# Forget sums of the first attention: selector matmuls on TensorE, or broadcast rows added by VectorE; and a reordered opening

## The diff under test

The selector matmuls go. The forget sums are stored once to a buffer in device memory, and each head's row is fetched from there into all 128 partitions, through a ring of six. VectorE adds this row to the scores with the sign turned and takes the running minimum in one instruction, writing into the tile of probabilities; the exponential reads from there, and the score bank is free once that instruction is done. In the opening x's first quarter is asked for ahead of the first weights, the orders on VectorE and ScalarE change, and the statistic's hook moves from tile 24 to tile 17 and the row's from tile 32 to tile 24.

```diff
             A_v = sb(c, "A_v", [128, 4, 1024])
-            A_c3 = sb(c, "A_c3", [128, S], BF16)
-            A_sel = sb(c, "A_sel", [128, 16, 128], BF16)
             A_cw = ring(c, "A_cw", 4, [16, S])
             A_onr = sb(c, "A_onr", [16, S])
-            A_cmid = sb(c, "A_cmid", [16, S], BF16)
+            A_cb = ring(c, "A_cb", 6, [128, S])
             A_P = ring(c, "A_P", 6, [128, S])
...
                         q.wait_ge(*free[b])
-                        free[b] = s_top[pre, j.n] if pre == "B" else s_exp[pre, j.n]
+                        free[b] = s_exp[pre, j.n] if pre == "E" else s_top[pre, j.n]
                         for w in spec["ready"](u, j):
...
                     lambda m: s_step["forget", 0] if m == 24 else s_ev["ain", m],
-                    {24: [xstat("mix0")], 32: [row("mix0")]})
+                    {17: [xstat("mix0")], 24: [row("mix0")]})
             project_rows(ST["av"], xhalf, lambda k: s_xlo["mix0", k], lambda ci, tb: s_aev["av", ci, tb])
 
             def A_ready(u, j):
-                return [s_ev["ain", u.p], s_ev["ain", 8 + u.p], s_step["forget", "c"], d_sel["sel"], d_idb["idb"],
-                        d_mk["mk"], d_id["id"]]
+                return [s_ev["ain", u.p], s_ev["ain", 8 + u.p], d_idb["idb"], d_mk["mk"], d_id["id"]]
 
             attention("A", A_units, dict(
                 P=A_P, PT=A_PT, before=nothing, among=nothing, to=in_order, ready=A_ready, vready=s_aev["av", 1, 3],
                 q=lambda u, j, s: A_q[64 * j.par:64 * j.par + 64, u.p, 128 * s["qb"]:128 * s["qb"] + 128],
                 k=lambda u, j, s: A_k[64 * j.par:64 * j.par + 64, u.p, 0:s["n"]],
-                more=lambda j, s: [(s["n"] - 128, 128, identb[:, :], maskb[:, 0, :]),
-                                   (0, s["n"], A_sel[:, j.h, :], A_c3[:, 0:s["n"]])],
+                more=lambda j, s: [(s["n"] - 128, 128, identb[:, :], maskb[:, 0, :])],
                 v=lambda u, j, kb: A_v[:, kb, 64 * j.h:64 * j.h + 64],
...
                             sc = bank(pre, "score", j.n)[:, s["c0"]:s["c0"] + s["n"]]
-                            if pre == "B":
-                                q.wait_ge(*spec["biased"](u))
+                            if pre != "E":
+                                q.wait_ge(*spec["biased"](u, j))
                                 i = e.tensor_tensor_reduce(
...
             e.tensor_tensor(line[:, 0:1], col("gq1"), col("gk1"), ALU.mult).then_inc(*s_ones("gqk"))
-            lo(0)
-            xlo("mix0", 0, "mix0")
-            xlo("mix0", 1, "mix0")
-            lo(1)
-            for k in range(2, 8):
-                xlo("mix0", k, "mix0")
-            lo(2)
-            for k in range(1, 8):
+
+            def add_first(k):
                 q.wait_ge(*s_psq["mix0", k])
                 if k > 1:
                     q.wait_ge(*s_acc["mix0", k - 1])
                 e.tensor_tensor(qsum[:, :], qsum[:, :], first_squares[k - 1][:, :], ALU.add).then_inc(*s_acc(("mix0", k)))
+
+            for k in range(8):
+                xlo("mix0", k, "mix0")
+                if k < 2:
+                    lo(k)
+                elif k > 2:
+                    add_first(k - 2)
+                if k == 3:
+                    lo(2)
+            add_first(6)
+            add_first(7)
+            lo(3)
             factors("mix0", rc("mix0"))
+            lo(4)
 
...
                 q.wait_ge(*s_zero["A"])
-                done(e.tensor_tensor_scan(s2[:, :], A_onr[:, :], z[:, :], 0.0, ALU.mult, ALU.add), 4)
-                done(e.tensor_copy(A_c3[0:16, :], s2[:, :]), 5)
-                done(e.tensor_tensor(s3[:, :], s2[:, :], A_c3[0:16, :], ALU.subtract), 6)
-                done(e.tensor_copy(A_cmid[:, :], s3[:, :]), 7)
-                done(e.tensor_copy(A_c3[32:48, :], A_cmid[:, :]), 8)
-                done(e.tensor_tensor(s3[:, :], s3[:, :], A_cmid[:, :], ALU.subtract), 9)
-                done(e.tensor_copy(A_c3[64:80, :], s3[:, :]), "c")
+                done(e.tensor_tensor_scan(s2[:, :], A_onr[:, :], z[:, :], 0.0, ALU.mult, ALU.add), "c")
 
...
             over(ST["av"], lambda g: None)
-            attention("A", A_units, dict(P=A_P, st=A_st, before=nothing, among=nothing, out=out_split("A")))
+            attention("A", A_units, dict(P=A_P, st=A_st, before=nothing, among=nothing, out=out_split("A"),
+                                         bias=lambda u, j, s: A_cb[j.h % 6][:, 0:s["n"]],
+                                         biased=lambda u, j: d_cb[j.h % 6]["cb", j.h]))
             out_projection(ST["aout"], "ffn0", "ffn0", lambda m: d_x[m // 2]["x"])
...
             attention("B", B_units, dict(P=B_P, PT=B_PT, st=B_st, before=nothing, among=B_among, keep=B_keep, bias=B_bias_of,
-                                         biased=lambda u: d_bias[min(u.g, 1)]["bias", u.p], out=B_out))
+                                         biased=lambda u, j: d_bias[min(u.g, 1)]["bias", u.p], out=B_out))
 
...
                             q.wait_ge(*s_turn[pre, j.n - 6])
-                        of = p if pre == "B" else bank(pre, "score", j.n)
+                        of = bank(pre, "score", j.n) if pre == "E" else p
                         for si, s in enumerate(j.segs):
                             c = slice(s["c0"], s["c0"] + s["n"])
-                            scale = E_factor("q", s["qb"], j.h) if pre == "E" else -1.0 if pre == "B" else 1.0
+                            scale = E_factor("q", s["qb"], j.h) if pre == "E" else -1.0
                             i = e.activation(p[:, c], of[:, c], ACT.Exp, bias=top[:, si:si + 1],
...
 
-            hi(0)
             for k in range(8):
                 xhi("mix0", k, "mix0", d_x[k // 2]["x"])
-                if k in (1, 3):
-                    hi(1 + k // 2)
-            hi(3)
+                if k < 2:
+                    hi(k)
+                elif k == 3:
+                    hi(2)
+            hi(4)
             xnorm("mix0")
...
                 e.tensor_tensor(out[:, :], x[:, k, :], x[:, k, :], ALU.mult).then_inc(*s_psq(("mix0", k)))
-            load(A_sel[:, :, :].bitcast(U16), a["sel"], d_sel, "sel")
-            e.memset(A_c3[:, :], 0.0)
             e.memset(A_onr[:, :], 1.0).then_inc(*s_zero("A"))
+
+            q.wait_ge(*s_step["forget", "c"])
+            load(a["csum"], A_cw[2][:, :], d_csum, "csum")
+            q.wait_ge(*d_csum["csum"])
+            for h in range(16):
+                if h >= 6:
+                    q.wait_ge(*s_top["A", A_units[3 * ((h - 6) // 2) + 2].jobs[-1].n])
+                load(A_cb[h % 6][:, :], a["csum"][h:h + 1, :].broadcast_to([128, S]), d_cb[h % 6], ("cb", h))
 
...
             for i in range(4):
+                e.dma_start(x[:, 2 * i:2 * i + 2, :], a["xT"][:, 2 * i:2 * i + 2, :]).then_inc(*d_x[i]("x"))
                 if i < NRAW:
                     load(i)
-                e.dma_start(x[:, 2 * i:2 * i + 2, :], a["xT"][:, 2 * i:2 * i + 2, :]).then_inc(*d_x[i]("x"))
             for c in range(NRAW, NCH):
...
             for n, v in arrays.items()}
+    args["csum"] = nc.dram_tensor("csum", (16, S), F32, kind="Internal").ap()
     args["out"] = nc.dram_tensor("out_0", (128, 8, S), F32, kind="ExternalOutput").ap()
```

More of the change, by code:

```diff
@@ L388, in build @@
         d_w = [sem(f"d_w{i}", 16) for i in range(NRAW)]
-        d_sel = sem("d_sel", 16)
+        d_csum, d_cb = sem("d_csum", 16), [sem(f"d_cb{i}", 16) for i in range(6)]
         d_bias = [sem(f"d_bias{g}", 16) for g in range(2)]
@@ L2096, in host_consts @@
     o["maskb"] = bits(m)
[L2097 to L2101, removed]
     slopes = np.exp2(-8.0 * np.arange(1, 25) / 24).astype(f).reshape(3, 8)
```

## The program it belongs to

```python
def rms_norm(x, g):
    xf = x.astype(jnp.float32)
    y = xf * lax.rsqrt(jnp.mean(xf * xf, axis=-1, keepdims=True) + RMS_EPS)
    return (y * g.astype(jnp.float32)).astype(x.dtype)

def forgetting_attention(q, k, v, log_f):        # 16 heads of 64
    ...
    c = jnp.cumsum(log_f.astype(jnp.float32), axis=1).transpose(0, 2, 1)
    outs = []
    for i in range(S // Q_BLOCK):                # Q_BLOCK = 128
        ...
        s = jnp.einsum("bqhd,bkhd->bhqk", q[:, q0:q1], k[:, :q1]).astype(jnp.float32) * scale
        s = s + c[:, :, q0:q1, None] - c[:, :, None, :q1]
        causal = jnp.arange(q0, q1)[:, None] >= jnp.arange(q1)[None, :]
        p = jax.nn.softmax(jnp.where(causal, s, -jnp.inf), axis=-1)
        outs.append(jnp.einsum("bhqk,bkhd->bqhd", p.astype(v.dtype), v[:, :q1]))
    return jnp.concatenate(outs, axis=1)
```

## Baseline

| what | value |
|---|---|
| measured time, median of three | 2708.5 us |
| profiled execution, own time / span | 2709.89 us / 2708.1 us |
| TensorE busy, share of the span | 2648.1 us, 98% |
| VectorE / ScalarE / GpSimd busy | 1363.4 / 969.0 / 110.1 us |
| TensorE's share of the chain that ended last | 93% |
| stretch 190 to 210 us (attention): TensorE, VectorE, ScalarE busy | 19.89, 13.97, 14.71 of 20 us |
| stretch 0 to 20 us (opening): TensorE, VectorE, ScalarE, GpSimd busy | 9.88, 12.87, 11.92, 13.73 of 20 us |
| stretch 20 to 60 us: TensorE busy, granted clock | 33.86 of 40 us, 0.91 |
| first projection matmul starts | 9.72 us |
| VectorE's seven additions of squares | 21.95 to 27.42 us |
| statistic's hook / row's hook on TensorE | 28.57 / 39.15 us |
| VectorE's maxima over 256 scores (16 of them, mean of one) | 415 ns |
| last forget function of ScalarE | 46.01 us, 0.72 us long |

### One profiled run, no edit

How to read it: one execution, slowest core, us unless ns; L and a number is a source line. 1 busy time by engine, 2 the same in 40 slices (tenths; PEclk the granted TensorE clock), 3 DMA queues, 4 the chain that set the end, 5 groups by cost and what they waited for, 6 DMA issues and landing times.

```text
span 2708.1 us, 31159 instructions
## 1 busy us (share of the span) xinstructions
PE 2648.1 (98%) x12622; PEld 2151.2 (79%) x12630; DVE 1363.4 (50%) x2065; ACT 969.0 (36%) x1532; POOL 110.1 (4%) x110
## 2 busy tenths in 40 slices
PE   7999999999999999999998999999999999999999
PEld 6866888888788778888775788888888688888887
DVE  5445674664433777366557454344452155544342
ACT  3155442343215654244444433223313233422231
POOL 2000000000000000000013000000020400000000
PEclk9999999999999999999998999999999999999999
DMA  4301223233222122323220133323233022223232
GB/s 146 101 32 32 94 94 101 94 101 102 94 94 70 40 86 94 101 94 109 91 86 32 40 101 94 101 94 101 91 111 110 8 92 92 97 94 101 93 97 90
DMA packets 65232, 236.59 MB, mean 87 GB/s; under 512 B 7360, under 2 KB 7488, under 8 KB 64960
## 3 DMA queue, kind: packets, MB, share of 16 engines
q1 hardware_dynamic: 63648, 229.38, 26.0%
q0 software_dynamic: 1440, 5.21, 0.6%
HBM read 232.46 MB, written 2.10 MB: 87 GB/s over the span
## 4 chain that ended last, share of the span: by engine, by line
PE 93%; DVE 3%; ACT 3%; issue 1%; DMA 0%; another core or an unknown queue 0%; SPq 0%; DVEq 0%; ACTq 0%
PE ps L427 28%; PE ps L429 28%; PE ps L428 28%; PE ps L534 2%; PE ps L573 1%; PE ps L812 1%; PE ps L554 1%; PE ps L799 1%; PE ps L540 1%; PE ps L506 0%; ACT m_E_P L1651 0%; ACT m_B_P L1651 0%; DVE m_wsp L850 0%; PE ps L492 0%; PE ps L678 0%
## 5 line engine op out<-in xcount | busy, mean ns | idle before, releaser
L427 PE MATMUL ps<-m_xs,m_wsp 128*128 128x512 f32 x2232 | 879.5, 394 | 20.8 <-DVE m_xs L861 10.9
L429 PE MATMUL ps<-m_xs,m_wsp 128*128 128x512 f32 x2232 | 871.5, 390 | 0.0
L428 PE MATMUL ps<-m_xs,m_wsp 128*128 128x512 f32 x2232 | 871.1, 390 | 0.0
L1548 ACT ACTIVATE m_wsp<-m_raw 128x1024 fp32r<-128x1024 f32 x429 | 447.5, 1055 | 804.7 <-PE ps L429 770.8
L850 DVE TENSOR_TENSOR m_wsp<-m_raw,m_wsp 128x1024 fp32r<-128x1024 f32 x429 | 521.4, 1230 | 208.7 <-ACT m_wsp L1548 208.5
L427 PEld LDWEIGHTS ps<-m_xs,m_wsp 128*128 128x128 f32 x2232 | 420.8, 189 | 114.5 <-issue 18.4
L428 PEld LDWEIGHTS ps<-m_xs,m_wsp 128*128 128x128 f32 x2232 | 421.2, 189 | 89.3 <-issue 3.1
L429 PEld LDWEIGHTS ps<-m_xs,m_wsp 128*128 128x128 f32 x2232 | 420.6, 188 | 88.8
L900 DVE TENSOR_TENSOR m_x<-m_x,ps 128x512 f32<-128x512 f32 x104 | 71.1, 687 | 317.5 <-PE ps L429 317.5
L427 PE MATMUL ps<-m_wsp,m_xs 128*128 128x512 f32 x320 | 125.9, 393 | 0.0
L429 PE MATMUL ps<-m_wsp,m_xs 128*128 128x512 f32 x320 | 125.7, 393 | 0.0
(11 more groups left out here) (293 smaller groups left out, 3222.5 us busy)
## 6 DMA issues: line engine op xcount, KB each, us to landing
m_raw<-in_w SPq DMA_DIRECT2D x429, 512.0 KB, 3.3
m_x<-in_xT SPq DMA_DIRECT2D x4, 512.0 KB, 8.8
m_B_bias<-in_biasB POOLq DMA_DIRECT2D x8, 256.0 KB, 3.2
out<-m_x SPq DMA_DIRECT2D x8, 256.0 KB, 2.2
m_O_D<-in_decay POOLq DMA_DIRECT2D x1, 1024.0 KB, 5.1
m_A_sel<-in_sel POOLq DMA_DIRECT2D x1, 512.0 KB, 3.8
m_O_cs<-in_ropeo POOLq DMA_DIRECT2D x1, 512.0 KB, 4.0
m_E_wt<-in_gmw POOLq DMA_DIRECT2D x1, 256.0 KB, 3.1
```

The lines of the kernel that those rows point to most:

```text
L427: e.matmul(out, lh, rh, start=first, stop=False)
L428: e.matmul(out, lh, rl, start=False, stop=False)
L429: return e.matmul(out, ll, rh, start=False, stop=final)
L1548: e.activation(wsp[n % NSP][:, 0, :], raw[n % NRAW][:, :], ACT.Copy).then_inc(*s_hi(n))
```

## Expected

The prediction took TensorE, busy for 98% of the span, to bound the kernel. From 2708.5 us it took 5.8 us for the attention and 4.5 us for the opening, giving 2698.2 us, range 2693.5 to 2703.5.

## On the chip

Run time stayed within half a per cent, down by 0.42%.

The changed kernel takes 2698.26 us, the median of five runs (2695.98 to 2699.5), against 2708.5 us before. The ratio is 0.9958, with a 95% interval of 0.9944 to 0.9973: 10.2 us less by the medians, and the interval is clear of no change.

A forecast was written before the change was run, and what follows sets the result against it.

The forecast's parts named there:

- TensorE sets the pace, so only its queue and its waits count: Whole kernel: TensorE is busy for 98% of the span, so only shortening its queue or its waits gains time.
- The selector matmuls are worth 8.5 us: First attention: dropping the matmuls that add forget sums, 16 heads times 1280 columns at 2.4 a nanosecond, frees 8.5 us.
- A third of that goes into waits, so 5.8 us are gained: First attention: the maximum-to-copies chain grows 0.2 us, TensorE arrives 0.3 us sooner; a third of 8.5 us lost, 5.8 gained.
- The broadcast loads hide: First attention: loads of the forget-sum rows run some three pairs of heads ahead, so they hide.
- The opening gains 4.5 us net: Opening: two TensorE waits on VectorE, 6.1 us, go; 1.6 us of new waits are charged; net 4.5 us gained.
- 1.6 us of new waits: Opening: added squares delay x's last tile on VectorE while the statistic is due after 17 tiles, not 24; costs 1.6 us.
- Low parts ahead of the factors remove both waits: Opening: computing the weights' low parts before the norm's factors removes both TensorE waits on VectorE, 6.1 us.
- Fetching x first trades places with the weights: Opening transfers: fetching x first only trades places with the weights; no gain was counted.

## Review

### Why the prediction was right on the sum, and wrong in the size of two terms

The prediction was 2698.2 us, 5.8 us from the attention and 4.5 us from the opening; measured were 2698.26 us. The total is right; two of its terms were not, and their errors cancelled. The kernel got faster because TensorE has less to do and less to wait for, in three places: 5.1 us by the end of the projections, from two waits on VectorE (6.1 us) that became one (2.5 us) and from less time at the lower clock; 3.9 us in the attention, from 8.5 us of selector matmuls left out; and 1.2 us at a later norm.

- **TensorE sets the pace, so only its queue and its waits count.** Right for the opening. In the attention it was nearly so: with the selectors in place a pair of heads took 10.31 us, and without them and without waits (ScalarE's copies put ahead of its exponentials) it takes 9.10 us, where 10.31 - 1.07 gives 9.24. Some 0.14 us a pair were waits even before.
- **The selector matmuls are worth 8.5 us.** Right as work freed: 0.16 us for 384 columns. The Trainium skill, "TensorE: Matmul & The Clock Gate", section "Back-to-back issue gap", gives columns / 2.4 + 2.5 ns for an isolated matmul at full clock, which would be an estimate of 162 ns; the trace of the kernel before agrees, with 0.16 us between the starts of two matmuls.
- **A third of that goes into waits, so 5.8 us are gained.** This is the first term that was mis-sized: in the attention's stretch 3.86 us came, and 4.7 us and not 2.8 went into waits. The mechanism named was the right one: maximum, exponential and copy of the transposes follow each other on VectorE and ScalarE and hold the weighted sums. The third was a guess, though, that the prediction's own numbers did not give. It had the chain 0.2 us longer and TensorE 0.3 us earlier at one unit of each pair of heads; 0.5 us over eight pairs is 4.0 us. The traces have 0.36 us of new waits at that unit, and 0.26 us at the unit ahead of it, which the prediction did not look at. Most of this is not the longer instructions: with the forget sums left out and the old, shorter instructions back, the stretch was 82.84 us against 83.91, so the lengthening costs 1.1 us. The other 3.6 us are the chain as it stood before the change, which the selector matmuls had hidden.
- **The main cause of the attention's small gain is ScalarE's order.** In each step its exponentials, which wait for VectorE, stand ahead of copies of the transposes that are already due (in the changed kernel the transposes end at 204.21 us and their copies start at 204.81, behind the last exponential), and TensorE's weighted sums wait for the copies. With only these two turned round, the pair went from 9.86 to 9.10 us and the kernel from 2698.26 us (0.9958 of before) to 2691.86 us (0.9928), with all else of the change kept; 6.5 us of it lie in the attention.
- **The broadcast loads hide.** Right: pairs with and without loads under way took 9.86 us alike.
- **The opening gains 4.5 us net.** Near, by two errors that cancel; this is the second mis-sized term. The prediction took off the two waits on the low parts of weights (6.1 us), which did go, and charged 1.6 us of new waits. The new wait, on a low part of x, was 2.53 us, 0.9 us more. Against that the cost of the lower clock behind a wait was put at nothing, and it gave 1.7 us back: some 3.4 us of full-speed time were lost behind the two old waits and 1.7 us behind the new one. 6.1 - 2.5 + 1.7 is 5.3 us; the trace has 5.50 us from the first matmul to the copy of v's second half, of which a later first matmul takes 0.37 us.
- **Low parts ahead of the factors remove both waits.** They did, together with the earlier hooks. By itself this is worth nothing: with the hooks put back to 24 and 32 tiles and the low parts left early, TensorE waited 3.34 us for the next chunk behind ScalarE's forget functions, and the kernel took 2703.28 us, 148.87 us from the first matmul to the copy of v against 148.07 before, some 1.7 us of it by the lower clock behind that wait, which lasted longer than before. With the hooks moved alone that stretch was 145.44 us: both waits were gone, but the statistic waited 3.50 us for the squares, and the lower clock behind it took 3.4 us. With both it was 142.57 us.
- **Fetching x first trades places with the weights.** Not told apart: the first matmul started at 9.72, 10.56 and 10.88 us in three traces with the old order of transfers and at 10.09 to 10.70 us in five with the new one. That order was not tried alone.
- **Why the total came out to the microsecond.** By chance: the attention gave 1.9 us less than predicted in its own stretch, the opening 0.6 us more, and 1.2 us came at a norm some 1900 us later, where VectorE's diagonal now starts just ahead of a GpSimd multiplication and no longer just behind it. All five traces with the new attention have that, and the three without it do not; the prediction did not have it at all.

### What to carry to other kernels

When work is taken off the engine that sets the pace, look in the timeline at how long before its use each operand was ready: what is removed beyond that slack becomes a wait, here 3.6 of 8.5 us, with 1.1 us more for the longer instructions. In a software pipeline, try letting an in-order engine do first what is already due and last what still waits for another engine; here that order alone was worth 6.5 us of the attention, more than the new attention's own 3.9. A hook that starts a chain through several engines is to be moved together with the work that makes its input: here the earlier hooks gave 2.6 us alone, the earlier low parts nothing alone, and both together 5.5 us, what the clock cost or gave back included. Where two engines become ready within 0.2 us of each other, a change far away can turn their order, so compare such a place in several traces before it is counted for or against the change.

### What was not expected of the hardware

A wait of TensorE often cost more than its length: after the two waits of 2.4 and 3.7 us in the kernel before, the granted clock was 0.65 and 0.64 over some 4 us, and after the 2.53 us wait in the changed kernel 0.57. After the waits of 3.34 and 3.50 us in the two kernels with only a part of the opening's change it was below 0.65 over two stretches of 4 us. After a wait of much the same length (2.3 us in the list of waits) in the kernel with the copies first, it did not fall:

```profile
16.00:20.00 4.00, 2.62 (x12) 1.82 (x10) 4.00 (x3) 3.09 (x5) 3.51 (x4) 1.00 0.12 47
20.00:24.00 4.00, 3.06 (x14) 2.58 (x15) 4.00 (x8) 1.07 (x1) 0.00 (x0) 1.00 0.38 131
24.00:28.00 4.00, 4.00 (x24) 3.46 (x22) 3.71 (x5) 0.00 (x0) 0.00 (x0) 1.00 0.00 0
```

That is 1.00 in all three stretches, and this kernel's opening, otherwise that of the changed kernel, was 1.5 us shorter (141.06 against 142.57 us). The Trainium skill, "TensorE: Matmul & The Clock Gate", section "Part 1: The HAM clock gate (the "warmup" mystery)", says that the gate goes by TensorE's recent activity and that what it does differs from run to run of one kernel; these traces agree, with 0.57 after one wait and 1.00 after the other.

VectorE's and GpSimd's instructions held each other up where they met: the same diagonal took VectorE 0.69 us when it started 0.02 us ahead of GpSimd's multiplication, and 1.63 us when it started 0.19 us behind it. TensorE's wait for it was 1.4 us in the one case and 2.5 us in the other.

The minimum and its result are two rows, 420 and 83 ns. The Trainium skill, "VectorE: DVE Perf Modes", section "Two Vector instructions with no wait between them", says that an operation that also writes out its accumulator is two instructions; the trace agrees.
